# An eight-core diffusion block: the input stage before the first head, re-ordered

## What was changed

- The transposes of blocks 2, 3 and 4 go by column tiles, in two parts of four (`pe_xtr(b, p)`), all of a block's rows in a part, and each part is evicted (`act_hx(b, p)`, `dve_hx(b, p)`) and waited for (`pe_hx`) by itself. On TensorE the first part of block 2 stands between `pe_v0(0)` and `pe_v0(1)`; the parts of blocks 3 and 4 stand between the two halves of `pe_v0(2)` and `pe_v0(3)`. A k pair's first four column tiles start when part 0 is there. VectorE takes column tiles 4 and 5 of block 2, and 0, 1, 4, 5 of block 3.
- The PSUM banks of head 0's pairs, v, context and z tiles are exchanged to fit.
- SP loads all tiles 8 to 17 before the first key transpose.
- ScalarE spreads the rotation table before the first row tile; the decays stand 0; 1 and 2; 3 between the evictions. `act_stat(12)` stands in front of `act_hx(2, 0)`.
- VectorE and GpSimd rotate both k of blocks 0 and 1 first, then the xb of tiles 8 to 11 come, then both q. `dve_masks2` moves from the end of `dve_start` to in front of `dve_rope(0, 3, "k")`.
- Modulation groups 8 to 11 have weight buffers of their own (over `xs` 2 and 3 and `xb` 0 to 3), are loaded later, and their matmuls stand behind backward steps 10, 9, 7 and 6 of head 0; their `dve_ab` stand behind steps 9, 8, 6 and 5.

```diff
@@ build
+    m = Cursor(nc, ya_at + 8192)
+    wm = wm + [m.take(f"wm{i}", [128, 2, 8, 128], BF16) for i in range(8, 12)]
...
+    rope_units = [(0, 0, "k"), (0, 1, "k"), (0, 0, "q"), (0, 1, "q")] + qk_units[4:]
-    hx_dve = {0: (0, 2, 4, 6), 2: (0, 1), 3: (0, 1), 4: (0, 1, 4, 5)}
+    hx_dve = {0: (0, 2, 4, 6), 2: (4, 5), 3: (0, 1, 4, 5), 4: (0, 1, 4, 5)}
@@ new on TensorE
+    def xtr_bank(b, kt):
+        return (4 if b == 2 or kt < 4 else 6) + kt % 4 // 2, (kt % 2) * (512 if b < 4 else 256)
+    def pe_hx(pe, b, p):
+        kts = range(4 * p, 4 * p + 4)
+        on_dve = [kt for kt in kts if kt in hx_dve[b]]
+        if on_dve:
+            pe.wait_ge(hxd_done.sem, hxd_done[b, on_dve[-1]])
+        pe.wait_ge(hxa_done.sem, hxa_done[b, 4 * p + 3])
+    def pe_xtr(pe, b, p):
+        rows = range(4 * b, 4 * b + 4) if b < 4 else range(16, 18)
+        if p == 0:
+            for t in rows:
+                pe.wait_ge(xb_done.sem, xb_done[t])
+        if b == 2 and p == 0:
+            pe.wait_ge(rope_mul.sem, rope_mul[0, 1, "k", 1])
+        elif b == 2:
+            pe_hx(pe, 2, 0)
+        elif b == 3 and p == 0:
+            pe_hx(pe, 2, 1)
+        elif b == 3:
+            pe.wait_ge(rope_mul.sem, rope_mul[0, 1, "q", 1])
+        else:
+            pe_hx(pe, 3, p)
...
@@ pe_v0(pe, b, halves=range(2))
+        for j in halves:
+            if b == 1:
+                pe.wait_ge(v_out.sem, v_out[0, 0, j])
@@ pe_back
+            if h == 0 and c in (10, 9, 7, 6):
+                pe_mod(pe, {10: 8, 9: 9, 7: 10, 6: 11}[c])
@@ pe_start
         pe_v0(pe, 0)
+        pe_xtr(pe, 2, 0)
         pe_v0(pe, 1)
-        for t in range(8, 12):
-            pe_xtr(pe, t)
+        pe_xtr(pe, 2, 1)
         pe_pair0(pe, 2, "k")
         pe_pair0(pe, 2, "q")
-        for t in range(12, 16):
-            pe_xtr(pe, t)
-        pe_v0(pe, 2)
+        pe_v0(pe, 2, [0])
+        pe_xtr(pe, 3, 0)
+        pe_xtr(pe, 3, 1)
+        pe_v0(pe, 2, [1])
...
-        for j in range(8, 12):
-            pe_mod(pe, j)
@@ act_start
+        for b in blocks:
+            act_rope(act, b)
...
+        act_decays(act, 0)
+        act_hx0(act, 3)
+        act_decays(act, 1)
+        act_decays(act, 2)
+        act_hx0(act, 5)
+        act_decays(act, 3)
+        act_hx0(act, 7)
         for t in range(8, 12):
             act_stat(act, t)
         act_v(act, 0, 0, 0)
         act_v(act, 0, 0, 1)
+        act_stat(act, 12)
+        act_hx(act, 2, 0)
         act_v(act, 0, 1, 0)
         act_v(act, 0, 1, 1)
-        act_hx(act, 2)
-        for t in range(12, 16):
+        act_hx(act, 2, 1)
+        for t in range(13, 16):
             act_stat(act, t)
...
@@ dve_start
         dve_rope(dve, 0, 0, "k")
+        dve_rope(dve, 0, 1, "k")
+        for t in range(8, 12):
+            dve_xb(dve, t)
         dve_rope(dve, 0, 0, "q")
...
         dve_rope(dve, 0, 1, "q")
+        dve_hx(dve, 2, 1)
+        dve_xb(dve, 12)
+        dve_xb(dve, 13)
         dve_rope(dve, 0, 2, "k")
+        dve_xb(dve, 14)
+        dve_xb(dve, 15)
         dve_rope(dve, 0, 2, "q")
+        dve_hx(dve, 3, 0)
+        dve_hx(dve, 3, 1)
+        dve_masks2(dve)
         dve_rope(dve, 0, 3, "k")
...
@@ pool_wm, pool_start
+        if j in (8, 9):
+            pool.wait_ge(xb_done.sem, xb_done[j + 2])
+        elif j >= 10:
+            pool.wait_ge(xtr_done.sem, xtr_done[4, 1])
...
         pool_rope(pool, 0, 2, "q")
+        pool_wm(pool, 8)
+        pool_wm(pool, 9)
         pool_rope(pool, 0, 3, "k")
         pool_rope(pool, 0, 3, "q")
+        pool_wm(pool, 10)
+        pool_wm(pool, 11)
@@ sp_start
         sp.wait_ge(mod_mm.sem, mod_mm[5])
-        for t in range(8, 12):
+        for t in range(8, 18):
             sp_x(sp, t)
...
+        for b in blocks:
+            sp_ktr(sp, 0, b)
```

More of the change, by code:

```diff
@@ L241, in build @@
     d_xs = [ev(f"d_xs{i}", [t for t in tiles if t % 8 == i], 16) for i in range(8)]
-    d_wm = [ev(f"d_wm{i}", [j for j in range(12) if j % 8 == i], 16) for i in range(8)]
+    d_wm = [ev(f"d_wm{j}", [j], 16) for j in range(12)]
     d_wh = [ev(f"d_wh{s}", heads, 16) for s in range(4)]
@@ L267, in build @@
     xtk_done = ev("xtk_done", range(8))
-    xtr_done = ev("xtr_done", range(8, NTC))
+    xtr_done = ev("xtr_done", [(b, p) for b in (2, 3, 4) for p in range(2)])
     rope_set = ev("rope_set", blocks)
@@ L385, in pe_xtk @@
         last.then_inc(xtk_done.sem, 1)
[L387 to L405, removed]
-            last = pe.transpose(psb(bank)[:, at:at + 128], xb[t % 8][:, kt * 128:(kt + 1) * 128], ident[:])
+    def pe_hx(pe, b, p):
[19 more added lines that the diff above has]
+            pe_hx(pe, 3, p)
+        for kt in range(4 * p, 4 * p + 4):
+            bank, at = xtr_bank(b, kt)
+            for i, t in enumerate(rows):
+                last = pe.transpose(psb(bank)[:, at + i * 128:at + (i + 1) * 128],
+                                    xb[t % 8][:, kt * 128:(kt + 1) * 128], ident[:])
         last.then_inc(xtr_done.sem, 1)
@@ L420, in pe_mod @@
             last = group(pe, out[:, 2 * half:2 * half + 2],
-                         [(wm[j % 8][:, half, kin, :], sc[:, kin, :]) for kin in range(8)])
+                         [(wm[j][:, half, kin, :], sc[:, kin, :]) for kin in range(8)])
         last.then_inc(mod_mm.sem, 1)
@@ L521, in pe_ctx0 @@
             pe.wait_ge(rope_mul.sem, rope_mul[0, 3, "q", 1])
-            pe.wait_ge(hxd_done.sem, hxd_done[4, 5])
-            pe.wait_ge(hxa_done.sem, hxa_done[4, 7])
-        group(pe, ps[j][:, 0:256], [(hcT[:, kt, tok], wh[:, 1, kt, :]) for kt in range(8)])
-        group(pe, ps[j][:, 256:512],
+            pe_hx(pe, 4, 0)
+            pe_hx(pe, 4, 1)
+        group(pe, ps[2 + j][:, 0:256], [(hcT[:, kt, tok], wh[:, 1, kt, :]) for kt in range(8)])
+        group(pe, ps[2 + j][:, 256:512],
               [(hcT[:, kt, tok], wh[:, 2, kt, :]) for kt in range(8)]).then_inc(ctx_mm.sem, 1)
@@ L554, in pe_z @@
         for kt in range(4 * i, 4 * i + 4):
-            last = pe.matmul(ps[z_bank(h, zn)][:], wh[:, 3, kt, dt * 128:(dt + 1) * 128], hxT[:, kt, tb * 512:(tb + 1) * 512],
+            last = pe.matmul(ps[zn % 4][:], wh[:, 3, kt, dt * 128:(dt + 1) * 128], hxT[:, kt, tb * 512:(tb + 1) * 512],
                              start=(kt == 0), stop=(kt == 7))
@@ L881, in act_z @@
         act.wait_ge(z_mm.sem, z_mm[h, zn])
[L882 removed]
+        act.activation(out=yaT[:, 2 * h + dt, tb * 512:(tb + 1) * 512], in_=ps[zn % 4][:],
                        func=AF.Silu).then_inc(z_out.sem, 1)
@@ L1304, in dve_start @@
         dve_rope(dve, 0, 3, "q")
-        dve_hx(dve, 4)
-        for j in range(8, 12):
-            dve_ab(dve, j)
-        dve_masks2(dve)
+        dve_hx(dve, 4, 0)
+        dve_hx(dve, 4, 1)
     def dve_back(dve, h):
@@ L1322, in dve_back @@
                 dve_kb(dve, h, (c - 7) // 4)
+            if h == 0 and c in (9, 8, 6, 5):
+                dve_ab(dve, {9: 8, 8: 9, 6: 10, 5: 11}[c])
     def dve_forward(dve, h, b):
```

136 lines of the change are left out of this document (54 added, 82 removed).

## What the kernel has to compute

```python
sh_x, sc_x, gt_x = split(silu(c) @ w_mod + b_mod, 3)      # the same for ctx, from c_ctx
hx = rms_norm(x, norm_g) * (1 + sc_x) + sh_x              # 2048 x 1024
hc = rms_norm(ctx, norm_g) * (1 + sc_c) + sh_c            # 256 x 1024
kc, vc = split(hc @ w_in[:, K and V columns])
s_f, s_b = context_states(kc, vc, lg_f, lg_b)
q, k, v, z_a, u, v_g, z_b, g_a, g_b = split(hx @ w_in)
q, k = axial_rope(q), axial_rope(k)                       # per head, 4 heads of 256
y_a = head_group_norm(ret_f + ret_b) * silu(z_a)          # two retention scans, chunks of 128
y_b = chunk_spatial_gating(u, v_g) * silu(z_b)
out = (sigmoid(g_a) * (y_a @ w_proj_a) + sigmoid(g_b) * (y_b @ w_proj_b)) @ w_out
return rms_norm(x + gt_x * out, final_norm_g)
```

## Where the time went without the edit

| | us |
|---|---|
| median of 3 runs (847.18 to 849.09) | 847.84 |
| the profiled execution: its time | 847.48 |
| its span, slowest core (core 6) | 846.4 |
| spans of the 8 cores | 839.9 to 846.4 |
| TensorE busy in the span | 787.5 (93%) |
| VectorE, ScalarE, GpSimd busy | 441.1, 413.1, 326.7 |

### Its profile

The page is one execution under the profiler, slowest core; times in us unless marked ns, Lnnn a source line. Parts: engine busy times, 40 slices in busy tenths (PEclk is TensorE's granted clock), DMA queues, the critical chain, the costliest instruction groups (busy, mean ns, idle before and its releaser), DMA issues.

```text
span 846.4 us, 14911 instructions; the slowest of 8 cores (839.9 to 846.4 us)
## 1 busy us (share of the span) xinstructions
PE 787.5 (93%) x4672; PEld 429.8 (51%) x4672; DVE 441.1 (52%) x747; ACT 413.1 (49%) x888; POOL 326.7 (39%) x409
## 2 busy tenths in 40 slices
PE   0387889999999999999999999999999999999997
PEld 0244455766667566655544545444444444444443
DVE  0326647787887787764424458882112211111576
ACT  2597447758766867786646562222111111111444
POOL 1205513771675267337622236662434232211000
PEclk9999999999999999999999999999999999999999
DMA  8997491115211522651126113001332322210485
GB/s 168 214 210 181 64 162 27 38 40 99 39 42 36 93 49 36 107 103 43 26 63 140 51 20 82 1 1 50 82 93 50 101 50 50 50 51 1 174 297 225
DMA packets 50220, 72.08 MB, mean 85 GB/s; under 512 B 36448, under 2 KB 36832, under 8 KB 48736
## 3 DMA queue, kind: packets, MB, share of 16 engines
q0 software_dynamic: 5904, 29.66, 20.2%
q1 hardware_dynamic: 44096, 41.21, 17.1%
q10 hardware_dynamic: 144, 0.26, 0.1%
HBM read 84.00 MB, written 8.39 MB: 109 GB/s over the span
## 4 chain that ended last, share of the span: by engine, by line
PE 84%; DMA 6%; ACT 4%; DVE 2%; issue 2%; POOL 1%; SPq 1%; ACTq 0%; DVEq 0%; POOLq 0%
PE ps L351 57%; PE ps L512 10%; PE ps L652 7%; PE ps L555 5%; DMA sb_wm<-wm 3%; DMA sb_xs<-x 2%; PE ps L617 2%; PE ps L572 1%; PE ps L759 1%; ACT sb_junk L809 1%; DVE sb_rtmp L1168 1%; POOL sb_q L1459 1%; DVE sb_rtmp L1167 0%; ACT sb_hxT L835 0%; ACT sb_hxT L820 0%
## 5 line engine op out<-in xcount | busy, mean ns | idle before, releaser
L351 PE MATMUL ps<-sb_hxT,sb_w4s 128*128 128x512 bf16 x512 | 115.7, 379 | 0.1
L1411 DVE TENSOR_TENSOR sb_sga<-ps,sb_sga 128x512 f32<-128x512 f32 x32 | 22.1, 692 | 174.9 <-ACT sb_sgb L1079 174.9
L1078 ACT ACTIVATE sb_sga<-ps 128x512 f32<-128x512 f32 x32 | 19.1, 597 | 178.2 <-PE ps L351 178.2
L1589 POOL TENSOR_TENSOR sb_mT<-sb_sga,sb_sgb 128x512 bf16<-128x512 f32 x32 | 40.4, 1263 | 155.0 <-DVE sb_sgb L1412 155.0
L512 PE MATMUL ps<-sb_hxT,sb_wh 128*128 128x512 bf16 x384 | 89.7, 379 | 0.0
L351 PEld LDWEIGHTS ps<-sb_hxT,sb_w4s 128*128 128x128 bf16 x512 | 50.0, 98 | 60.4 <-issue 0.2
L1473 POOL TENSOR_TENSOR sb_qfb<-sb_q,sb_qdec 128x256 bf16<-128x256 bf16 x64 | 42.9, 670 | 85.9 <-DVE sb_kS L1206 64.6
L1459 POOL TENSOR_TENSOR sb_k<-sb_rtmp 128x512 bf16<-128x512 f32 x32 | 41.3, 1310 | 80.6 <-DVE sb_rtmp L1168 80.6
L555 PE MATMUL ps<-sb_hxT,sb_wh 128*128 128x512 bf16 x256 | 65.9, 386 | 0.0
L351 PE MATMUL ps<-sb_hxT,sb_wZ 128*128 128x512 bf16 x256 | 60.4, 379 | 1.1 <-ACT sb_szb L1069 0.3
L351 PE MATMUL ps<-sb_yaT,sb_w4s 128*128 128x512 bf16 x256 | 60.5, 379 | 0.0
(11 more groups left out here) (162 smaller groups left out, 1442.4 us busy)
## 6 DMA issues: line engine op xcount, KB each, us to landing
sb_xs<-x SPq DMA_DIRECT2D x32, 512.0 KB, 7.5
sb_wh<-wh POOLq DMA_DIRECT2D x16, 512.0 KB, 8.5
sb_w4s<-w POOLq DMA_DIRECT2D x8, 1024.0 KB, 8.2
y<-sb_xs SPq DMA_DIRECT2D x15, 512.0 KB, 4.0
sb_wm<-wm POOLq DMA_DIRECT2D x12, 512.0 KB, 17.5
sb_wst<-wout SPq DMA_DIRECT2D x8, 512.0 KB, 4.1
sb_wU<-wB POOLq DMA_DIRECT2D x1, 2048.0 KB, 15.9
sb_wV<-wB POOLq DMA_DIRECT2D x1, 2048.0 KB, 14.8
```

Of the source, the lines that this page charges most:

```text
L351: last = pe.matmul(out, l, r, start=(i == 0), stop=(i == len(pairs) - 1))
L1589: pool.tensor_tensor(out=mT[:, dtile, tb * 512:(tb + 1) * 512], in0=sga[n % 2][:], in1=sgb[n % 2][:], op=ALU.add).then_inc(m_done.sem, 1)
```

## A guess before measuring

TensorE was taken to bound the kernel, with gains where it isn't at full clock before 122 us; 1.5 + 9.65 + 4.8 = 16.0 us off core 6's 847.48, adjusted to 832.0 us, range 828.5 to 837.5.

## On the chip

Faster: a run takes 1.7% less time than it did.

The changed kernel takes 833.65 us where the kernel before takes 847.92 on the same chip: a ratio of 0.9826, 95% interval 0.9809 to 0.9844, some 14.8 us less by the ratio. Run again on another chip it gave 0.9831 (0.9817 to 0.9844). Forecast: 832.0, range 828.5 to 837.5. Ratios leave out executions in which one half of the chip ran slow.

What follows compares the result with a forecast made beforehand.

Steps and rivals of the forecast that it cites:

- the sum for core 6: All gains on the profiled core 6: 16.0 us off 847.48, giving 831.5 before adjusting to the median and slowest core.
- A: kt loop and rotation table: no table copies before evictions, last matmuls at 59.3 for 60.76, 1.5 us gained.
- B: From the loop's end to the context's end: 42.1 us for 51.75, 9.65 us gained.
- the floor: From loop to context, TensorE's work at full clock without waits: 39.3 us.
- The wait in front of block 2: New TensorE wait of 1.2 us for block 2's first part, whose transposes now stand in front of v(1).
- C: Gating groups and first z tile: z tile at once at full clock, groups in backward steps, 4.8 us gained.
- VectorE as the bound: Rival, chance 0.17: GpSimd's additions slow each xb, 3.6 us on the path, 835.6 us.
- Loads that collide: Rival, chance 0.08: eight earlier x tiles slow the last loop weights, 3.2 us beyond the charge, 835.2 us.
- my estimate by turns: DMA engines alternating queues packet by packet: last weights cost 2.3 us instead of the charged 0.6, 833.7 us.
- Key transposes late: Rival, chance 0.06: backward chain waits at its entry for key transposes now behind x16 and x17, 840 us.
- Low clock in the backward steps: Rival, chance 0.04: two-column gating matmuls put the clock to 1.2 GHz from step 10, 857 us, slower than before.

Runs made afterwards that it cites:

- after_again: The changed kernel with no edit, run again on another chip: 834.83 us in the median, ratio to the kernel before 0.9831.
- gates_end: Changed kernel with modulation groups 8 to 11 and their additions put back behind the context: ratio to the kernel before 0.9836.
- before_gates: Kernel before with only the move of modulation groups 8 to 11 into the backward steps, weights in own buffers: ratio 0.9959.
- rot_order: Changed kernel with VectorE's and GpSimd's old order of rotations and xb around tiles 8 to 11: ratio to the kernel before 0.9882.
- x_late: Changed kernel with the ten x loads waiting for modulation group 7 instead of 5: ratio to the kernel before 0.9869.

## Review

### Why the prediction was right, and where not

The time, 833.65, lies 1.65 above the forecast, inside the range and inside the forecast's own 829 to 834.5. The places of the gains were right; that the sum for core 6 came out within 0.6 us is in part luck, since A brought 0.4 more, by weights that came early in this execution, and B 0.9 less. By the steps:

- **A, 1.5.** Core 6: pair (1, q) at 60.13 for 62.05, 1.92. From group 7 to that pair it is 3.80 for 4.85, 1.05 of them; the rest is group 7 itself, 0.87 sooner, by more than the 0.3 that the step has (56.9 for 57.20), and it scatters more than that. Alone, the table's part is worth 1.6 us in the kernel before. On top of the other parts its worth is not clear of nothing (0.8 us, with an uncertainty of some 2), since on most cores the wait that B brings in front of block 2 is for tiles whose landing doesn't depend on the loop's end. I had both in the sum and did not see that one can eat the other. That the table fits in the gap before the first tile held on cores 1 and 6 only; I had read the gap of one core.
- **B, 9.65.** 43.02 for 51.75, so 8.73. The waits were 1.37, 0.53, 0.27 and 0.76, 2.93 for the 2.8 forecast, each at its place. The miss is the floor, 40.09 for 39.3, which I had priced as continuous work: the row in front of each of the four waits runs to the end of TensorE's pipeline, 0.16 more than the step from start to start (1.91 for a half v in front of a wait, 1.75 from 85.26 to 87.01 where none follows), and behind block 2's two parts v(1) takes 3.62 for 3.5 and the two pairs 7.03 for 6.92. Pair 2k was forecast at 74.2 and came at 74.01, the context's end at 102.6 and came at 103.15.
- **The wait in front of block 2** was worked out from VectorE's list (1.2), and on core 6 this is how it came. On most cores it is longer, up to 2.3 in the first run and 2.9 in after_again, where x8's landing and ScalarE's four statistics set it. This is the term that was mis-sized for the slowest core, with the clock behind it: 0.8 us more of a wait than forecast on core 4, and 1.5 of low clock behind it.
- **C, 4.8.** 8.12 to 1.73, less four times 0.40: 4.8. But gates_end shows that on top of the rest the move isn't what gives it. With the rest in place the weights land in time, and the groups at the end cost 1.97 us at full clock, little more than the 1.6 in the backward steps. The wait for gating weights goes in either of two ways: by the rest of the change, or by the move alone, which gave 3.5 us in before_gates. Of the rest it is not the earlier request that counts, since in gates_end the weights are asked for 9.4 us sooner but needed 10.2 sooner (103.60 for 113.80); it is that the last lands 13.8 us behind its issue for 19.7. That the z weights' place in the queue makes this difference was not tested by itself.
- **The rivals.** VectorE as the bound: no; core 4's has 2.69 us without work ahead of block 2's second evictions, and TensorE's waits at blocks 3 and 4 are 0.5 and 0.76. In rot_order it became one. (By the sums above it, the time that VectorE has to spare is 39.3 - 35.8 = 3.5, not the 3.3 of the prediction; nothing turns on it.) Loads that collide: not seen. Group 7 came 0.45 later by x_late's comparison, less than the scatter, where the rival had 3.8 in all and my estimate by turns 2.3. Core 6's two queues from 54.63, just behind the first x packets, to group 7:

```profile
q0 software_dynamic: 39, 0.15, 57.9%
q1 hardware_dynamic: 37, 0.15, 37.2%
```

Here q0 carries the weights and q1 the x tiles. The Trainium skill (DMA: Bandwidth & Descriptors, section on queues, rings and completion order) has each DMA engine take turns between queues, a packet at a time, and core 6's counts agree, 39 packets to 37 (in after_again's core 0 it is 68 to 46). What failed in my estimate was the step from turns to time. A packet of the weights holds an engine longer than one of x, so the weights kept 57.9% of the engines' time here and 70.8% there, where the rival gave them 37.9%; and the first x packets moved some 3.6 us behind their issue (50.73), so that only the last 2 us of the loop's loads met them. Key transposes late: no wait for keys. Low clock in the backward steps: the granted clock of core 6 is 1.00 from 103.15 to 141.

What B consists of, by undoing: the rotations' order 4.3 us, the loads' order 4.7, the two parts 1.4 (not clear of nothing). They add up to more than B, and each came with a clock that falls on some cores; as with C, a part's price depends on what else is in place.

### What to carry to other kernels

A part's worth is what a run with it undone shows, on top of the rest: two edits can each remove the same stall, and a gain in front of a wait for a load is lost in it. When work is split or reordered, ask for the whole queue of the engine that feeds it: here ScalarE's statistics stood in front of the evictions that v(1) needed, whatever TensorE's order was. For a program on eight cores, read a gap or a wait on all of them before it is priced, and allow for the core on which late loads and the low clock behind its longest wait come together; it need not be the core that was slowest before.
